# Hybrid attention and convolution layer: fixed transposes in the first step, an alternating first merge, a last tile in halves

**Profiler page.** How to read it: one execution, slowest core, us unless ns; L and a number is a source line. 1 busy time by engine, 2 the same in 40 slices (tenths; PEclk the granted TensorE clock), 3 DMA queues, 4 the chain that set the end, 5 groups by cost and what they waited for, 6 DMA issues and landing times.

```text
span 1554.9 us, 28999 instructions; the slowest of 8 cores (1551.0 to 1554.9 us)
## 1 busy us (share of the span) xinstructions
PE 1500.1 (96%) x11719; PEld 850.3 (55%) x11872; DVE 942.1 (61%) x1440; ACT 702.7 (45%) x1166; POOL 143.0 (9%) x286
## 2 busy tenths in 40 slices
PE   4999999999999999999999999999899999999996
PEld 2445445576576665666765567666344444444442
DVE  4677777335956657567577584685944444445444
ACT  4445544355655545645456454565322222222222
POOL 4121122000000000000000000001100000000001
PEclk9999999999999999999999999999999999999998
DMA  9855545322420332413215122153942333233224
GB/s 213 173 116 105 114 99 100 59 52 36 88 35 20 66 60 45 71 15 71 50 28 98 22 49 64 26 91 59 182 106 79 99 94 109 82 109 102 70 73 149
DMA packets 63014, 127.40 MB, mean 82 GB/s; under 512 B 8224, under 2 KB 29856, under 8 KB 62880
## 3 DMA queue, kind: packets, MB, share of 16 engines
q1 hardware_dynamic: 44544, 91.98, 22.1%
q0 software_dynamic: 18336, 33.56, 15.3%
HBM read 127.03 MB, written 32.05 MB: 102 GB/s over the span
## 4 chain that ended last, share of the span: by engine, by line
PE 88%; DVE 7%; ACT 2%; issue 2%; DMA 1%; SPq 0%; POOL 0%; POOLq 0%; DVEq 0%; ACTq 0%
PE ps L391 52%; PE ps L671 13%; PE ps L991 7%; PE ps L1017 6%; PE ps L774 6%; PE ps L737 3%; DVE X L810 2%; PE ps L436 1%; DMA X<-xw 1%; DVE X L748 1%; ACT X L381 1%; DVE X L789 1%; DVE X L820 1%; DVE X L831 0%; DVE X L384 0%
## 5 line engine op out<-in xcount | busy, mean ns | idle before, releaser
L391 PE MATMUL ps<-hnT,wbf 128*128 128x512 bf16 (+1 forms) x2903 | 651.1, 374 | 11.4 <-issue 2.9
L391 PEld LDWEIGHTS ps<-hnT,wbf 128*128 128x128 bf16 x3008 | 281.7, 98 | 317.3 <-issue 10.9
L381 ACT ACTIVATE X<-ps 128x512 bf16<-128x512 f32 (+2 forms) x320 | 219.3, 695 | 211.0 <-PE ps L391 206.9
L748 DVE TENSOR_TENSOR X<-X,et 128x512 bf16<-128x512 bf16 x384 | 159.7, 424 | 208.2 <-ACT X L744 198.6
L744 ACT ACTIVATE X<-ps 128x512 bf16<-128x512 f32 x384 | 207.9, 597 | 149.7 <-PE ps L737 143.6
L391 PE MATMUL ps<-hnT,X 128*128 128x512 bf16 (+1 forms) x1126 | 244.3, 368 | 1.9 <-DVE X L820 0.3
L671 PE MATMUL ps<-wbf,hnT 128*128 128x128 bf16 x3744 | 231.1, 222 | 0.0
L671 PEld LDWEIGHTS ps<-wbf,hnT 128*128 128x128 bf16 x3744 | 223.9, 123 | 1.0
L996 DVE SCALAR_TENSOR_TENSOR hnT<-hnT,ps 128x512 f32<-128x512 f32 x128 | 87.6, 687 | 152.1 <-PE ps L991 152.1
L391 PEld LDWEIGHTS ps<-hnT,X 128*128 128x128 bf16 x1152 | 108.3, 98 | 127.0 <-issue 2.2
L892 ACT ACTIVATE hnT<-ps,cf 128x512 f32<-128x512 f32 x128 | 87.5, 683 | 145.6 <-PE ps L391 145.6
(11 more groups left out here) (48 smaller groups left out, 876.7 us busy)
## 6 DMA issues: line engine op xcount, KB each, us to landing
X<-xw SPq DMA_DIRECT2D x80, 512.0 KB, 5.9
wbf<-w_in POOLq DMA_DIRECT2D x95, 256.0 KB, 6.0
y<-X SPq DMA_DIRECT2D x32, 512.0 KB, 3.8
X<-w_in POOLq DMA_DIRECT2D x17, 256.0 KB, 12.0
ga_s<-X SPq DMA_DIRECT2D x32, 128.0 KB, 3.1
X<-ga_s SPq DMA_DIRECT2D x8, 512.0 KB, 8.3
X<-gc_s SPq DMA_DIRECT2D x8, 512.0 KB, 8.9
gc_s<-X SPq DMA_DIRECT2D x24, 128.0 KB, 5.5
```

What stands on the lines that cost most here:

```text
L381: return op("act", lambda e: e.activation(out=out, in_=in_, func=AF.Copy), reads=reads, writes=writes)
L391: fns.append(lambda e, kt=kt: e.matmul(bv.cols(c0, n), lhsT=wf(kt), rhs=hnT.cols(kt * WT + t0, n), start=(kt == 0), stop=(kt == 7)))
L748: op("dve", lambda e, hh=hh, eoff=eoff: e.tensor_tensor(out=prv.ap(hh * 512, [[256, 2], [1, 256]]), in0=prv.ap(hh * 512, [[256, 2], [1, 25 ...
```

**Timings so far.**

| | before |
|---|---|
| median of 3 runs | 1556.21 us |
| profiled execution | 1556.4 us |
| its span on the slowest core | 1554.9 us |
| TensorE busy | 1500.1 us, 96% |
| VectorE busy | 942.1 us, 61% |
| ScalarE busy | 702.7 us, 45% |
| GpSimd busy | 143.0 us, 9% |
| chain that ended last | PE 88%, DVE 7%, ACT 2%, issue 2%, DMA 1% |

**Computes.**

```python
hn = _rmsnorm(x, norm_g)
proj = hn @ w_in                     # D_MODEL 1024 -> 9216
q, k, v, z_a, hc, gb, gc, z_b, g = split(proj)
# A: three dilated attention groups, 64 keys per side, merged by their denominators
a = (silu(z_a) * attn) @ w_attn_out
# B: short centred convolution of width 3
u = gc * hc
conv = conv_w[0] * u[t-1] + conv_w[1] * u[t] + conv_w[2] * u[t+1]
c = (silu(z_b) * (gb * conv)) @ w_conv_out
g_a, g_c = split(sigmoid(g + b_gate))
y = x + (g_a * a + g_c * c) @ w_o
return _rmsnorm(y, final_g)          # 16384 + 2 * 8192 tokens, all f32
```

**Modification.** In the first convolution step, the transposes of tiles 4 and 5 stand after the third projection, those of 6 and 7 after the fourth, and that of tile 8 behind the step; tiles 5 and 7 are evicted by ScalarE in place of VectorE. In later steps the tile pipeline is issued ahead of the convolution's store. The merge of chunk 0 takes its steps in the order 0, 4, 1, 5, 2, 6, 3, 7; three of its gate weights are loaded in the last attention unit, and the buffers of the gate weights and of the odd chunks have changed places. The residual tiles 30 and 31 get buffers of their own (those of the even chunks), loaded in the last chunk's third step. The last four tiles take PSUM banks of the ring, and the last tile is added, squared, scaled and stored in two halves of 512 columns.

```diff
-                cp = dve_copy if (i < 9 and i % 2) else act_copy
+                cp = dve_copy if (i < 5 and i % 2) else act_copy
...
+            if mid2 is not None:
+                mid2()
...
-                    conv_step(ct, c, (lambda: pipe([(TS, 4), (ES, 4)])) if stepi == 0 else None)
+                    if stepi == 0:
+                        conv_step(ct, c, lambda: pipe([(TS, 4), (TS, 5), (ES, 4), (ES, 5)]),
+                                  lambda: pipe([(TS, 6), (TS, 7), (ES, 6), (ES, 7)]))
+                        pipe([(TS, 8), (ES, 8)])
+                        stepi += 1
+                        continue
+                    conv_step(ct, c)
                     stepi += 1
-                    if stepi == 1:
-                        for i in range(5, 9):
-                            pipe([(TS, i), (ES, i)])
-                        continue
+                    p1_until(21.5 + (stepi - 8) * 1.3)
                     stores.pop(0)()
-                    p1_until(21.5 + (stepi - 8) * 1.3)
...
-        GA_ = [xb(16384, 4096, BF16), xb(40960, 4096, BF16)]
-        GC_ = [xb(20480, 4096, BF16), xb(45056, 4096, BF16)]
-        gx_ = [xb(24576 + 2048 * i, 2048, BF16) for i in range(8)]
+        GA_ = [xb(16384, 4096, BF16), xb(24576, 4096, BF16)]
+        GC_ = [xb(20480, 4096, BF16), xb(28672, 4096, BF16)]
+        gx_ = [xb(o_, 2048, BF16) for o_ in (45056, 47104, 34816, 32768, 36864, 38912, 40960, 43008)]
...
                         c_weights_1()
+                        c_weights_2(range(3))
                         load_chunk(0)
...
-        c_weights_2()
+        c_weights_2(range(3, 8))
...
+        x3t_ = [xb(16384, 4096, F32), xb(20480, 4096, F32)]
+        def x3_slot(i):
+            return (4 + i - 30, x3t_[i - 30]) if i >= 30 else (i % 4, x3_[i % 4])
...
+        def out_last(i, b0):
+            ...
+            for nh in range(2):
+                ...
+                pe_group(fns, reads=R_mrg[m] + [x for w_ in wo_ for x in w_.r], writes=[R_bank[b0 + nh]])
+                op("dve", lambda e, xh=xh, bv=bv: e.scalar_tensor_tensor(
+                    out=xh, in0=bv.cols(0, 512), scalar=0.5, in1=xh, op0=ALU.mult, op1=ALU.add),
+                   reads=[R_bank[b0 + nh]] + xhr, writes=xhr)
+                op("act", lambda e, xh=xh, nh=nh: e.activation(out=junk_.v.cols(512 * nh, 512), in_=xh, func=AF.Square,
+                                                               accum_out=stat.cols(c0 + nh, 1)),
+                   reads=xhr, writes=junk_.r + [R_st])
+            op("pool", lambda e: e.tensor_tensor(out=stat.cols(c0, 1), in0=stat.cols(c0, 1), in1=stat.cols(c0 + 1, 1),
+                                                 op=ALU.add), reads=[R_st], writes=[R_st])
+            ...
+            for nh in range(2):
+                xh, xhr = x3h[nh]
+                op("dve", lambda e, xh=xh, nh=nh: e.scalar_tensor_tensor(
+                    out=xh, in0=xh, scalar=stat.cols(c0 + 2, 1), in1=fgV.cols(512 * nh, 512),
+                    op0=ALU.mult, op1=ALU.mult), reads=xhr + [R_st] + R_et, writes=xhr)
+                dma("sp", "d_y%d" % (s - 2 * nh), bass.AP(y_d, 128 * i * D + 512 * nh, [[D, 128], [1, 512]]),
+                    xh, reads=xhr)
...
         for c in range(8):
-            for dt_ in range(8):
+            for pos_ in range(8):
+                dt_ = (0, 4, 1, 5, 2, 6, 3, 7)[pos_] if c == 0 else pos_
                 merge_step(c, dt_)
...
+                if c == 7 and pos_ == 2:
+                    x3_load(30)
+                    x3_load(31)
...
-        for k in range(4):
-            out_tick((6, 0, 2, 4)[k])
+        b0 = (aring["i"] + 2) % 6
+        for k in range(3):
+            out_tick((b0, 6, (b0 + 2) % 6)[k])
         out_fin(done["fin"])
+        out_last(31, (b0 + 4) % 6)
```

**Predicted.** The prediction took the kernel to be bound by TensorE (busy 96% of the span). First step 4.3, merge 5.5 and tail 4.7 summed to 14.5 us off 1556.2: likeliest 1542 us, range 1536 to 1550.

**Outcome.** Change in run time: +1.8%.

The changed kernel took 1582.9 us (median) against 1556.2 us: ratio 1.0175, 95% interval 1.0163 to 1.0187. It is 1.75% slower, where 14 us less had been forecast. The profiled execution has a span of 1580.7 us on its slowest core, 25.8 us more than before.

A forecast was written before the change was run, and what follows sets the result against it.

The forecast's parts named there:

- The strongest way to the other side: Merge: gate weights of tiles 4 and 5, needed earlier, stop TensorE 10 us; the rest gives only 8; time near 1560.
- the alternating merge: Start of the merge: gate projections put between VectorE-heavy steps win back 5.5 of 8.4 us lost to idling and clock.
- The first step: First convolution step: second step about 3.3 us earlier, plus half of a 2 us clock loss; 4.3 us in all.
- The tail: End of the kernel: bank wait skipped, residual tile no longer awaited, half tiles shorten the chain; 4.7 us in all.
- a bank: End of the kernel: TensorE skips its 1.46 us wait for a bank.
- a residual tile that came late: End of the kernel: last addition no longer waits for its residual tile, which held it over 2 us after the matmuls.
- halves: End of the kernel: half tiles shorten the chain of eviction, square and scaling by about 1 us.

**Why the prediction was wrong.**

**The main cause, and the step that failed: the price of the early loads.** The change loads three gate weights of the merge early, during the last attention unit. In the prediction's sum these loads cost nothing, and its rival let them cost time only at their own use in the merge. The third weight lies in an unused part of that unit's key buffer. The kernel orders its work by declared regions, and the score matmuls declare the whole buffer, so the unit's second score group waited 28.3 us for a weight that it doesn't use. The weight took 26.2 us to land, behind 2 MB of branch weights and the other two gate weights. Afterwards TensorE had fallen to the granted clock of 0.50 (1.2 GHz), and eight matmuls took 3.62 us in place of 1.89. Together with the slow matmuls the stretch grew by 31.0 us. Three runs show it: with the read declared for the unit's own tiles alone, all loads unchanged, the kernel took 1559.0 us in place of 1582.9, and the wait was gone; with that weight issued ahead of the branch weights the wait was 12.0 us and the time 1567.3; with nothing but the new places and early loads put into the kernel before, the wait was 28.5 us and the time 1588.2 against 1556.8.

**The strongest way to the other side** had been put as gate weights that land too late for their own use in the merge, some 10 us of waiting and 1560 us. The right load was suspected, but for the wrong reader: its own use waited nowhere in the changed kernel. Only with the false wait gone did TensorE wait in the merge for gate and branch weights, 3.0 and 1.0 us. What that costs stands below, under the alternating merge.

**The first step: right.** 4.3 us were expected from the transposes at fixed places. The wait of 3.47 us for an eviction is gone, the second step began 4.9 us earlier (0.5 of it was there before the first step began), the window from 40 to 50 us had the full clock (1.00, against 0.79 before), and the last attention unit was reached 5.5 us earlier (3.7 and 3.2 us on the slowest cores of the kernels with the narrow read, in the new and in the old order).

**The alternating merge: a term that failed beside it.** 5.5 us were to come back because gate projections would fill TensorE's idle time while VectorE is full. The total work was counted; the PSUM banks were not, and late weights stood only in the rival. A step with its gates takes four banks of a ring of six, and the two left-over attention-gate projections hold banks of the same ring until VectorE, far behind, has used them. So TensorE came to banks that were not free: it waited 3.2 us for the attention gate's product and 3.2 us for a branch product, where before it had waited 3.9 and 0.8. On the slowest cores the merge up to its first output projection took 52.2 us in place of 49.9, and 55.9 once the false wait no longer hid the late weights.

The cores of two runs tell the two causes apart. With the score matmuls' read narrowed and nothing else changed, TensorE waited for no weight on one core only; there the stretch took 49.7 us, as before (48.4 to 50.0 on the eight cores), so the shared banks took the whole gain. With the attention gates in two other banks as well, both waits on VectorE were gone on every core, and on one core no weight was late either: there the stretch took 41.8 us. By these two cores, one from each run, the banks cost about 8 us, and with neither cause the kernel gains more than the 5.5 us that were counted. Late weights, and the slow matmuls behind them, cost the slowest cores some 6 us with the shared banks (55.9 against 49.7) and 7 with the others (49.2 against 41.8).

The whole kernel took 1559.0 us with the read narrowed, 1551.2 with the old order of the merge besides, and 1549.7 with the alternating order and the other banks. The loss of 7.8 us to the old order is mostly late weights: on the slowest cores TensorE waited 4.8 us for weights in the alternating merge and 0.7 us in the old one. The old order was not run with the other banks, so what alternating gives when both have them stays open.

The Trainium skill (Perfetto Trace Analysis, "Optimization Strategy") says that interleaving regimes with different contended engines may help. This case agrees only where neither a bank nor a weight was late: 41.8 us on that core, against 48.4 to 50.0 before.

**The tail: right for one term of three.** 4.7 us were expected, from a bank, a residual tile that came late, and halves. The last five tiles' matmuls took 17.4 us in place of 19.1, so the bank of 1.46 us came back. The residual tile had held the last addition until 2.4 us after the matmuls, and over 2 us of that were counted. After the change the addition still began 1.7 us after them, for another reason: the change writes the scaling of the tile before ahead of it on VectorE, where it had stood behind it, and that scaling waits for GpSimd's statistics. The halves were to save about 1 us and saved nothing: from the start of the last addition to the end it took 9.4 us in place of 9.0. The tail gained 1.9 us in all on the slowest core, and nothing on two cores whose residual tile had come sooner (401.4 and 401.5 us from the first output projection to the end before, 401.5 after).

**The sum.** Without the false wait and in the old order of the merge, the first step and the tail are what is left: 1551.2 us, 5.6 below the 1556.8 before, where 9.0 had been counted for those two.

**What to carry to other kernels.**

When a buffer is put into the unused part of another, read who declares the whole of that other one: a free address is not a free dependency, and the wait is as long as the queue ahead of the load. When work is reordered to fill an engine's idle time, count the PSUM banks that each step takes and how long the slow engine holds them, and when the weights of the new order land, beside the busy time. The device time is that of the slowest core: look at the others too, since a core that escapes one wait shows what the next one costs. In a tail, look at what stands ahead of the last piece on its engine before cutting that piece in two.

**What the runs showed of the hardware.**

A load of 256 KB that GpSimd issued ahead of 2 MB of branch weights, behind two other loads of its size, still took 12.8 us to land, while two loads of 512 KB of SyncE's queue were under way; issued behind the 2 MB it took 26.2 us. I had reckoned with some 6 to 12 us for the first.

After the stop of 28.3 us the granted clock of TensorE stood at 0.50, and the next eight matmuls of 128x512 took 3.62 us against 1.89 a little later.
